# A hybrid decoder layer on eight cores: evictions, loads and casts reordered in the first tiles, and the last tile's step regrouped into halves

## What was changed

In the first tiles ACT evicts SV, q/k, SU and V of a tile before the next weight cast, where casts stood first. The load of wsT moves from before RG to after RG, with the staging slots renumbered for it, and DVE masks wsT later. The loads of the rotary tables of positions 4 to 7 move from among the ZV chunks to after the loads of w_ple. PE does sgu(3) between the two halves of out(0). On POOL, three sgm products stand ahead of the wgate loads, and r2(2), r2(3) and the cast of x of tile 4 (xt) ahead of casts of p (pt). After the sample tile DVE gates that tile before it rotates the next q. In the last step z(ZK) and z(SV) stand earlier, z(RG) stands between the two halves of the output projection of tile 15, and the transposes, their copies by ACT, the residual add of tile 15 and the matmuls of both tiles are split in halves of four row groups; the halves of tile 16's gate end one after the other.

```diff
@@ -82,8 +82,8 @@
...
 NSTG = 7
-STG_NAMES = ([("w", nb, c) for nb in W_BLOCKS[:5] for c in range(4)] + ["wsT"]
-     + [("w", nb, c) for nb in W_BLOCKS[5:] for c in range(4)])
+STG_NAMES = ([("w", nb, c) for nb in W_BLOCKS[:6] for c in range(4)] + ["wsT"]
+     + [("w", nb, c) for nb in W_BLOCKS[6:] for c in range(4)])
 PLAIN_NAMES = [("wout", k) for k in range(4, 8)] + [("wple", k) for k in range(2)] + ["wsTs", "x4"]
@@ -185,7 +185,7 @@
...
         act_s = sems("act", "sq xta wa vb sv su sg g2 qk sbf mx dump x1 th so lsq tsq tx1a tth")
-        dve_s = sems("dve", "ident xtd wd rotq rotk st6 mv svn vx sc S gst gmv ot mixa d x1 x1b th y vm km s1 sgb wsT wsTs td tx1 tx1b tg ty")
+        dve_s = sems("dve", "ident xtd wd rotq rotk st6 mv svn vx sc S gst gmv ot mixa d x1 x1b th y vm km s1 sgb wsT wsTs td tx1 tx1b tg ty lx1")
         pool_s = sems("pool", "mhalf ms rstd rms e2 dd qr kr vh ve rs sgm mixb gve grs ms2 rstd2 pt xt vx7 tms")
@@ -417,12 +417,11 @@
...
         w_chunk(ZV, c)
-        rope_load(4 + c)
-    plain("wsT", wsT_d.rearrange("p g n -> p (g n)"))
     e.dma_start(out=gn[:], in_=gn_d).then_inc(d_c["ld_gn"], 16)
...
         w_chunk(RG, c)
+    plain("wsT", wsT_d.rearrange("p g n -> p (g n)"))
     for c in range(4):
@@ -435,7 +434,11 @@
...
         plain(("wple", k), w_ple_v[:, k, :])
+    rope_load(4)
+    rope_load(5)
     p_load(1)
+    rope_load(6)
+    rope_load(7)
     plain("wsTs", wsTs_d.rearrange("p g n -> p (g n)"))
@@ -723,9 +726,9 @@
...
     out_half(0, 0)
-    out_half(0, 1)
     e.wait_ge(dve_s["mixa"], 3)
     sgu(3)
+    out_half(0, 1)
     e.wait_ge(act_s["mx"], 2)
@@ -841,15 +844,15 @@
...
     z(last, ZQ)
+    z(last, ZK)
     sgu(last - 1)
...
     gate(last - 2)
-    z(last, ZK)
+    z(last, SV)
     e.wait_ge(dve_s["mixa"], last)
...
     ple(last - 2)
-    z(last, SV)
     e.wait_ge(act_s["x1"], last - 1)
@@ -863,44 +866,69 @@
...
     sgu(last)
-    z(last, RG)
     e.wait_ge(act_s["th"], last - 1)
     out_half(last - 1, 0)
-    out_half(last - 1, 1)
-    e.wait_ge(act_s["mx"], last)
-    mixtr(last)
+    z(last, RG)
+    for k in range(8):
+        if k == 4:
+            e.wait_ge(dve_s["mixa"], last + 1)
+            for h in range(4):
+                m = e.transpose(out=PTv[:, h, :], in_=VX[s][:, h * 128:(h + 1) * 128], identity=identb[:])
+            m.then_inc(pe_s["mxt"], 1)
+        m = e.matmul(out=gb(og(last - 1) + 1), lhsT=A[sl(last - 1)][:, k, :], rhs=wout[:, k, 512:1024], start=(k == 0), stop=(k == 7))
+    m.then_inc(pe_s["out"], 1)
+    e.wait_ge(act_s["sg"], last + 1)
     e.wait_ge(act_s["mx"], last + 1)
-    e.wait_ge(act_s["sg"], last + 1)
-    e.wait_ge(act_s["g2"], last + 1)
-    for n in range(2):
-        for k in range(8):
-            m = e.matmul(out=ZZ[:, n * 512:(n + 1) * 512], lhsT=A[s][:, k, :], rhs=wout[:, k, n * 512:(n + 1) * 512], start=(k == 0), stop=(k == 7))
+    for n in (1, 0):
+        if n == 0:
+            e.wait_ge(pool_s["mixb"], last + 1)
+            for h in range(4):
+                m = e.transpose(out=PTv[:, 4 + h, :], in_=KRB[s][:, h * 128:(h + 1) * 128], identity=identb[:])
+            m.then_inc(pe_s["mxt"], 1)
+            e.wait_ge(act_s["g2"], last + 1)
+        for k in range(4):
+            e.matmul(out=ZZ[:, n * 512:(n + 1) * 512], lhsT=A[s][:, k, :], rhs=wout[:, k, n * 512:(n + 1) * 512], start=(k == 0), stop=False)
+    e.wait_ge(act_s["mx"], last + 2)
+    for n in (1, 0):
+        for k in range(4, 8):
+            m = e.matmul(out=ZZ[:, n * 512:(n + 1) * 512], lhsT=A[s][:, k, :], rhs=wout[:, k, n * 512:(n + 1) * 512], start=False, stop=(k == 7))
         m.then_inc(pe_s["tout"], 1)
-    x1tr(last - 1)
-    e.wait_ge(dve_s["d"], last)
-    e.wait_ge(act_s["x1"], last)
-    for k in range(8):
-        e.matmul(out=gb(og(last - 1)), lhsT=A[sl(last - 1)][:, k, :], rhs=wgate[:, k, 0:512], start=(k == 0), stop=(k == 7))
+    q = last - 1
+    e.wait_ge(dve_s["lx1"], 3)
+    for k in range(4):
+        m = e.transpose(out=PTv[:, k, :], in_=QK[sl(q)][:, k, :], identity=identb[:])
+    m.then_inc(pe_s["x1t"], 1)
     e.wait_ge(dve_s["mixa"], last + 1)
...
     ple(last - 1)
-    e.wait_ge(dve_s["tx1b"], 1)
+    e.wait_ge(dve_s["lx1"], 4)
+    e.wait_ge(act_s["x1"], last)
+    for n in range(2):
+        for k in range(4):
+            e.matmul(out=gb(og(q) + n), lhsT=A[sl(q)][:, k, :], rhs=wgate[:, k, n * 512:(n + 1) * 512], start=(k == 0), stop=False)
+        if n == 0:
+            e.wait_ge(dve_s["lx1"], 6)
+            for k in range(4, 8):
+                m = e.transpose(out=PTv[:, k, :], in_=QK[sl(q)][:, k, :], identity=identb[:])
+            m.then_inc(pe_s["x1t"], 1)
+    e.wait_ge(act_s["x1"], last + 1)
+    for n in range(2):
+        for k in range(4, 8):
+            m = e.matmul(out=gb(og(q) + n), lhsT=A[sl(q)][:, k, :], rhs=wgate[:, k, n * 512:(n + 1) * 512], start=False, stop=(k == 7))
+        if n == 0:
+            e.wait_ge(dve_s["tx1b"], 1)
+            for k in range(4):
+                m = e.transpose(out=PTv[:, k, :], in_=QK[s][:, k, :], identity=identb[:])
+            m.then_inc(pe_s["tx1"], 1)
+    m.then_inc(pe_s["gate"], 1)
+    e.wait_ge(dve_s["td"], 1)
+    e.wait_ge(act_s["tx1a"], 1)
     for k in range(4):
+        e.matmul(out=ZZ[:, 0:512], lhsT=A[s][:, k, :], rhs=wgate[:, k, 0:512], start=(k == 0), stop=False)
+    e.wait_ge(dve_s["tx1b"], 2)
+    for k in range(4, 8):
         m = e.transpose(out=PTv[:, k, :], in_=QK[s][:, k, :], identity=identb[:])
     m.then_inc(pe_s["tx1"], 1)
-    for k in range(8):
-        m = e.matmul(out=gb(og(last - 1) + 1), lhsT=A[sl(last - 1)][:, k, :], rhs=wgate[:, k, 512:1024], start=(k == 0), stop=(k == 7))
-    m.then_inc(pe_s["gate"], 1)
-    e.wait_ge(dve_s["td"], 2)
-    e.wait_ge(act_s["tx1a"], 1)
-    for mm in range(2):
-        for k in range(4):
-            e.matmul(out=ZZ[:, mm * 512:(mm + 1) * 512], lhsT=A[s][:, k, :], rhs=wgate[:, k, mm * 512:(mm + 1) * 512], start=(k == 0), stop=False)
-        if mm == 0:
-            e.wait_ge(dve_s["tx1b"], 2)
-            for k in range(4, 8):
-                m = e.transpose(out=PTv[:, k, :], in_=QK[s][:, k, :], identity=identb[:])
-            m.then_inc(pe_s["tx1"], 1)
     e.wait_ge(act_s["th"], last)
@@ -908,10 +936,13 @@
...
     e.wait_ge(act_s["tx1a"], 2)
-    for mm in range(2):
-        for k in range(4, 8):
-            m = e.matmul(out=ZZ[:, mm * 512:(mm + 1) * 512], lhsT=A[s][:, k, :], rhs=wgate[:, k, mm * 512:(mm + 1) * 512], start=False, stop=(k == 7))
-        m.then_inc(pe_s["tgate"], 1)
+    for k in range(4, 8):
+        m = e.matmul(out=ZZ[:, 0:512], lhsT=A[s][:, k, :], rhs=wgate[:, k, 0:512], start=False, stop=(k == 7))
+    m.then_inc(pe_s["tgate"], 1)
+    e.wait_ge(dve_s["td"], 2)
+    for k in range(8):
+        m = e.matmul(out=ZZ[:, 512:1024], lhsT=A[s][:, k, :], rhs=wgate[:, k, 512:1024], start=(k == 0), stop=(k == 7))
+    m.then_inc(pe_s["tgate"], 1)
 
@@ -1029,37 +1060,37 @@
...
         w_cast(SV, c)
-    w_cast(SU, 0)
     sv(0)
     qk(0)
+    w_cast(SU, 0)
     sv(1)
+    qk(1)
     w_cast(SU, 1)
-    qk(1)
     w_cast(SU, 2)
-    w_cast(SU, 3)
     sv(2)
     qk(2)
+    w_cast(SU, 3)
     sv(3)
+    qk(3)
     w_cast(ZV, 0)
+    su(0)
     w_cast(ZV, 1)
+    su(1)
     w_cast(ZV, 2)
-    qk(3)
-    su(0)
-    su(1)
+    su(2)
     w_cast(ZV, 3)
-    su(2)
     su(3)
+    vb(0)
     w_cast(RG, 0)
-    vb(0)
+    vb(1)
     w_cast(RG, 1)
-    vb(1)
+    sbf(0)
     w_cast(RG, 2)
-    sbf(0)
+    vb(2)
     w_cast(RG, 3)
-    vb(2)
-    w_cast(SG, 0)
     sbf(1)
     vb(3)
+    w_cast(SG, 0)
     w_cast(SG, 1)
@@ -1071,12 +1102,12 @@
...
     sbf(3)
+    sg(2)
     mx(0)
     plain(("wout", 5), wout[:, 5, :], 1.0)
-    sg(2)
     sg(3)
+    plain(("wout", 7), wout[:, 7, :], 1.0)
     mx(1)
-    plain(("wout", 7), wout[:, 7, :], 1.0)
     dump(0)
@@ -1127,18 +1158,22 @@
...
     sg(last)
-    g2(last)
     q = last - 1
...
                      accum_out=ssq2(q) if n == 0 else sc_(q, 62, 63)).then_inc(act_s["lsq"], 1)
-    mx(last)
+        if n == 0:
+            g2(last)
+        e.wait_ge(pe_s["mxt"], last + 1 + n)
+        e.activation(out=A[s][:, 4 * n:4 * n + 4, :], in_=PTv[:, 4 * n:4 * n + 4, :], func=AF.Copy).then_inc(act_s["mx"], 1)
+    for i, n in enumerate((1, 0)):
+        e.wait_ge(pe_s["tout"], i + 1)
+        e.activation(out=flat(QK[s][:, 4 * n:4 * n + 4, :]), in_=ZZ[:, n * 512:(n + 1) * 512], func=AF.Square,
+                     accum_out=ssq2(last) if i == 0 else sc_(last, 62, 63)).then_inc(act_s["tsq"], 1)
     for n in range(2):
-        e.wait_ge(pe_s["tout"], n + 1)
-        e.activation(out=flat(QK[s][:, 4 * n:4 * n + 4, :]), in_=ZZ[:, n * 512:(n + 1) * 512], func=AF.Square,
-                     accum_out=ssq2(last) if n == 0 else sc_(last, 62, 63)).then_inc(act_s["tsq"], 1)
-    x1(last - 1)
+        e.wait_ge(pe_s["x1t"], last + n)
```

(59 more changed lines are left out.)

## The program it belongs to

```python
h = rms_norm(x, norm_pre)
z = h @ w_in                       # 1024 -> 3584: seven blocks of 512
su, sv = gelu(z[SU]), gelu(z[SV]); sg = z[SG]
v = layer_norm(sv)                 # spatial gating: a masked 128x128 mix of positions per group
a = silu(sg) * (su * (tril(w_s) @ v + b_s))
q, k = rotary(z[ZQ]), rotary(z[ZK]) * 128 ** -0.5
o, s_final = retention(q, k, z[ZV], s0)     # 4 heads of 128, chunks of 128, decayed state
b = silu(z[RG]) * group_norm(o)
x1 = x + rms_norm(concat(a, b) @ w_out)
y = x1 + sigmoid(x1 @ w_ple_gate) * (p @ w_ple_proj)
```

## Where the time went without the edit

| what | us |
|---|---|
| median of 3 runs | 439.54 (439.34 to 441.88) |
| the profiled execution's own time | 441.33 |
| span of the profile, slowest core | 439.8 |
| spans of all cores | 436.9 to 439.8 |
| PE busy | 398.8 (91% of the span) |
| DVE busy | 299.6 (68%) |
| ACT busy | 229.9 (52%) |
| POOL busy | 227.9 (52%) |

### Profiler output for the unedited kernel

How to read it: one execution, slowest core, us unless ns; L and a number is a source line. 1 busy time by engine, 2 the same in 40 slices (tenths; PEclk the granted TensorE clock), 3 DMA queues, 4 the chain that set the end, 5 groups by cost and what they waited for, 6 DMA issues and landing times.

```text
span 439.8 us, 8396 instructions; the slowest of 8 cores (436.9 to 439.8 us)
## 1 busy us (share of the span) xinstructions
PE 398.8 (91%) x2437; PEld 202.5 (46%) x2484; DVE 299.6 (68%) x607; ACT 229.9 (52%) x306; POOL 227.9 (52%) x319
## 2 busy tenths in 40 slices
PE   2889779879998999999899999999999999999975
PEld 1434344434453544545454554445454555454432
DVE  1398769757847485948867576768594848575755
ACT  3546756544554554545364555556464647374432
POOL 1294228743456769673637363745545464535520
PEclk9999999999999999999999999999999999999998
DMA  7999999994273785926263645546344220110202
GB/s 200 320 319 306 299 292 215 224 230 131 98 223 114 139 117 110 147 64 177 88 187 103 183 130 149 164 126 186 108 133 98 84 75 35 61 37 0 74 0 98
DMA packets 49420, 64.22 MB, mean 146 GB/s; under 512 B 11488, under 2 KB 32992, under 8 KB 49376
## 3 DMA queue, kind: packets, MB, share of 16 engines
q1 hardware_dynamic: 39296, 58.43, 43.7%
q0 software_dynamic: 10080, 5.24, 9.8%
HBM read 55.28 MB, written 13.63 MB: 157 GB/s over the span
## 4 chain that ended last, share of the span: by engine, by line
PE 63%; issue 8%; DMA 8%; POOL 7%; DVE 6%; ACT 4%; SPq 2%; DVEq 0%; POOLq 0%; ACTq 0%
PE ps_z L528 29%; PE ps_g L601 12%; PE ps_g L617 8%; DMA s_stage<-w_in 6%; PE ps_g L626 3%; DMA s_xst<-w_in 2%; POOL s_su L1606 1%; POOL s_stat L1619 1%; PE ps_t L607 1%; PE ps_g L662 1%; POOL s_kr L1611 1%; POOL s_stage L1633 1%; PE ps_g L510 1%; PE ps_z L877 1%; PE ps_t L587 1%
## 5 line engine op out<-in xcount | busy, mean ns | idle before, releaser
L528 PE MATMUL ps_z<-s_win,s_xt 128*128 128x512 bf16 x922 | 219.9, 381 | 11.0 <-ACT s_win L924 3.6
L528 PEld LDWEIGHTS ps_z<-s_win,s_xt 128*128 128x128 bf16 x952 | 89.4, 98 | 111.4 <-issue 18.0
L601 PE MATMUL ps_g<-s_wout,s_xt 128*128 128x512 bf16 x248 | 58.9, 379 | 2.7 <-ACT s_xt L998 1.5
L617 PE MATMUL ps_g<-s_wgate,s_xt 128*128 128x512 bf16 x232 | 53.5, 379 | 0.7 <-issue 0.2
L1204 DVE TENSOR_TENSOR s_tmp<-ps_z,s_rope 128x512 f32<-128x512 f32 x34 | 23.4, 688 | 22.7 <-PE ps_z L528 22.7
L601 PEld LDWEIGHTS ps_g<-s_wout,s_xt 128*128 128x128 bf16 x256 | 24.0, 98 | 28.9 <-issue 3.4
L1600 POOL TENSOR_SCALAR s_stat<-s_stat 128x1 f32<-128x1 f32 x17 | 8.4, 496 | 54.3 <-DVE s_stat L1215 54.3
L617 PEld LDWEIGHTS ps_g<-s_wgate,s_xt 128*128 128x128 bf16 x240 | 22.5, 97 | 25.2 <-issue 0.2
L998 ACT ACTIVATE s_xt<-ps_t 128x1024 bf16<-128x1024 bf16 x17 | 17.4, 1024 | 31.1 <-PE ps_t L589 31.1
L1014 ACT ACTIVATE s_ba<-ps_g 128x1024 f32<-128x1024 f32 x16 | 16.4, 1023 | 31.8 <-PE ps_g L617 30.7
L1244 DVE TENSOR_TENSOR s_sc<-ps_g,s_dd 128x512 bf16<-128x512 f32 x16 | 11.0, 690 | 32.2 <-PE ps_g L548 32.2
(11 more groups left out here) (148 smaller groups left out, 693.1 us busy)
## 6 DMA issues: line engine op xcount, KB each, us to landing
s_x<-x SPq DMA_DIRECT2D x17, 512.0 KB, 7.2
s_stage<-w_in SPq DMA_DIRECT2D x17, 512.0 KB, 12.6
yp<-s_x SPq DMA_DIRECT2D x15, 512.0 KB, 3.4
s_xst<-xT SPq DMA_DIRECT2D x13, 512.0 KB, 7.9
s_ba<-w_in SPq DMA_DIRECT2D x7, 512.0 KB, 11.8
s_stage<-st SPq DMA_DIRECT2D x10, 256.0 KB, 5.4
ss_out<-s_stage SPq DMA_DIRECT2D x10, 256.0 KB, 3.0
s_rope<-rope SPq DMA_DIRECT2D x17, 128.0 KB, 9.6
```

The costliest lines, as they stand in the source:

```text
L528: m = e.matmul(out=zb(pos, nb), lhsT=A[sl(pos)][:, k, :], rhs=win[:, k, nb * 512:(nb + 1) * 512], start=(k == 0), stop=(k == 7))
L601: m = e.matmul(out=gb(og(pos) + n), lhsT=A[sl(pos)][:, k, :], rhs=wout[:, k, n * 512:(n + 1) * 512], start=(k == 0), stop=(k == 7))
L617: m = e.matmul(out=gb(gg(pos) + n), lhsT=A[sl(pos)][:, k, :], rhs=wgate[:, k, n * 512:(n + 1) * 512], start=(k == 0), stop=(k == 7))
```

## A guess before measuring

TensorE was taken as the limit through most of the execution, so only its waits can be won: 4 us at the start plus 2.7 at the end, less 0.5 for new waits, takes 439.5 to 433.3 us (range 430.0 to 437.5).

## Timing with the edit

Run time went down by 1.4%.

| what | before | after |
|---|---|---|
| median of the runs, us | 439.75 (4 runs, 439.34 to 441.88) | 434.2 (4 runs, 432.31 to 435.65) |
| ratio after to before | | 0.9856, 95% interval 0.982 to 0.9893 |
| the profiled execution's own time, us | 441.33 | 434.43 |
| span of the profile, slowest core, us | 439.8 | 432.8 |
| spans of all cores, us | 436.9 to 439.8 | 430.0 to 432.8 |

A forecast was written before the change was run, and what follows sets the result against it.

The forecast's parts named there:

- term for the start: First 100 us, weights loading and being cast: of 5.9 us and some shorter waits, 4 us won.
- The last step: Last step and end of the span: 2 us of waits plus 0.7 us at the end, 2.7 us in all.
- 2 us were counted for the waits: Last step: split copies and filled gaps take 2 us of TensorE's waits before the last output projection and the gate.
- 0.7 for the end: After the gate's first half: its tanh and adds run under the second half's matmuls, 0.7 us more.
- The steady steps: Steps between the start and the last step: stay as they are.
- waits of 1.84 and 2.60 us: Start, before ZV's first matmul and the first state product: go nearly whole with ScalarE's evictions ahead of its casts.
- earlier transfers of RG and SG: Start: RG comes 1 MB and SG 0.5 MB earlier, some 3 and 1.7 us.
- the transfers set the pace: Start, once the evictions stand ahead of the casts: transfers set the pace, at roughly 300 GB/s.

The follow-up runs named there:

- GpSimd's order back: Changed kernel with GpSimd's products and wgate loads of the first tiles in the order of the kernel before; 434.43 us, 0.9871 of the kernel before.
- cast later: Changed kernel with VectorE's cast of the fifth row group of w_out behind tile 1's gated product; 433.74 us, 0.9832 of the kernel before.

## Looking back

### Why the prediction was right, and what was right in it by chance

**The time.** 433.3 us were forecast, with 430.0 to 437.5 as the range; 434.2 us were measured, 1.4% under the kernel before. That the sum came so near is in part luck: its term for the start was 2.5 us too large, and the 2.1 us of the middle, which it did not have, and 0.5 us in the last step made up for that.

**The cause.** The gain is made in three places that do not depend on each other. In the traces (medians of eight cores) the last step and the end are 3.2 us shorter, the middle 2.1 us, the start 1.5 us, together 6.8 of the 7.0 us by which the span fell (437.5 to 430.5; medians do not add up exactly). The largest part is the last step: put alone into the kernel before, it gave 3.3 us of span and a time of 0.9931. TensorE no longer stands 1.61 us before the last output projection and 1.27 us before the gate; by the program, the halved transposes and copies let its matmuls start on what is ready. The tanh of the first half runs under the last eight matmuls and its adds begin there, so that 4.9 us instead of 5.5 remain after the last one.

**The last step was forecast at 2.7 us and gave 3.2.** The mechanism was right; 2 us were counted for the waits, where 2.7 came, and 0.7 for the end, where 0.55 came. The forecast knew only the two waits of 1.61 and 1.27 us. Three more, 1.4 us together, behind the last tile's rotation (for its rotated k, q/k copy and decayed v) went with them, and 1.2 us of new ones came for VectorE. Which of these the earlier z blocks won and which the halves was not tried apart.

**The steady steps were forecast as unchanged and gave 2.1 us.** That is the step missing from the sum. Between tiles 5 and 9 TensorE stood twice, 2.9 us together, before the product with p, waiting for VectorE's gated product of the tile before. Two orders of the change removed both: GpSimd takes the group-norm power of tile 4 before the norm chain of tile 5, and after the sample tile VectorE gates before it rotates. With these two orders put back, both waits returned, and the stretches took 46.97 and 50.01 us, as in the kernel before. The page of before shows where they stood: TensorE's row has eight tenths in two slices of the middle (counted from 0, slices 12 and 19, around 142 and 215 us) and nine in all others from slice 9 to 37. The prediction did not look there.

**The start was forecast at 4 us and gave 1.5.** The forecast counted on ScalarE's evictions ahead of its casts to remove TensorE's waits of 1.84 and 2.60 us, and on earlier transfers of RG and SG. The waits went, and the first spatial product comes 2.3 us earlier (77.9 to 75.6 us); 0.8 us of that is lost again before tile 4. Two things were wrong in that step.
- It credited ScalarE's evictions ahead of the casts. With ScalarE's old order put back and the loads left moved, both waits stay away on all eight cores (0.4 us or less each), the first spatial product comes at 75.6 us all the same, and tile 4 starts at 110.3 us, 1.9 earlier than in the changed kernel (112.2); over all executions of both the difference is 1.15 us of span. So the moved loads, with the small moves on the other engines, are worth 3.4 us (113.7 to 110.3), and ScalarE's new order takes 1 to 2 of them back. With the loads put back and ScalarE's new order kept, the first state product comes early too (57.9 us for 59.7), but tile 4 starts at 118.3 us in the traced execution and near 116 us in four others, by their spans: the evictions of RG then stand behind casts of SG that wait for their transfer. That the transfers set the pace was right, and it is the larger half of the start.
- It missed a wait that grows. In the changed order ScalarE evicts the third SG tile before it copies the first mixed tile and casts w_out, so GpSimd's products of tiles 1 and 2 run without a gap (2.50 us). VectorE's cast of a row group of w_out, which takes 0.75 us by itself and took 1.73 to 2.22 us in the kernel before, then takes 3.76 us, and ends 0.55 us after the second product. The gated product of tile 1 stands behind that cast, and TensorE waits 2.37 us for it (0.82 before, on core 0). Right after that wait its clock is granted at half (1.2 GHz) for 3.41 us on seven of eight cores (on the eighth it fell earlier, behind a wait of 2.01 us): eight matmuls take 3.16 us instead of 1.89 on core 0, and the stretch from the first spatial product to tile 4 36.6 us instead of the 35.8 of the eighth core. With the cast moved behind the gated product, tile 4 starts at 110.1 us and six cores keep the full clock.

**A reading that misled.** The two waits of 1.84 and 2.60 us were read on the slowest core. On the other seven the wait of 2.60 us, before the first state product, was 0.38 to 1.71 us, on five of them under 0.4, and the one of 1.84 us was 0.2 to 1.9 us. A sum made from the slowest core's waits says too much for a start that differs by 3 us between cores (tile 4 at 113.0 to 116.1 us).

**Stays open.** Which single place in ScalarE's order costs the 1 to 2 us was not tried; that it is the earlier eviction of the third SG tile is read from the timelines alone. Nor was any of the small moves on PE, VectorE and GpSimd in the start tried without the moved loads, so their share in the 3.4 us is not shown. No run had ScalarE's old order together with the later cast.

### What to carry to other kernels

Give each stretch of a pipelined kernel its own mark (one instruction of each tile) and compare stretch by stretch over all cores: behind tile 4 they agreed here to a few tenths of a microsecond and told apart orders that the times could not. The start differed by 3 us and more between cores, and in one kernel by 2 us between the traced execution and the others, so for a start look at the spans of all executions too. Before an eviction is put ahead of a cast or a load, look at what its result sets going on GpSimd, and whether VectorE has a cast from SBUF to do there on the way to something that TensorE needs. While weights were still arriving, moving back loads that are needed later was worth more here than the order of the engine that casts them: the wsT and rotary loads, up to 1 MB ahead of RG and SG, cost 6.1 us at tile 4 in the traced execution and 4.2 us of span over all executions. And look for the slices of a row that are one tenth under their neighbours: two of them marked two waits worth 2 us here.

### What the runs showed of the hardware

- **VectorE's casts wait for gaps in GpSimd's work.** The same cast (float32 to bf16, 128x1024, both in SBUF) took 0.75 us with GpSimd idle at its start, even where GpSimd began a product 0.24 to 0.37 us later; 1.73 to 2.23 us where GpSimd was computing at its start and ended a product 1.18 to 1.67 us on (kernel before, last step alone, GpSimd's order back), and 1.0 us where that product ended 0.45 us on (cast later); 2.54 us in the changed kernel with ScalarE's old order; and 3.76 us with two in a row. Wherever it was held up it ended 0.55 us after the product or the pair. The Trainium skill (SBUF — State Buffer, section "Who interferes with whom") says that VectorE in a two-port mode and GpSimd exclude each other for a whole instruction, whichever issues first. The exclusion agrees with the traces; the order does not quite, since the cast's record begins at 77.28 us, 0.7 us ahead of the first of the two products (77.99 us), while GpSimd, since 0.1 us, was issuing a load. Such an issue need not hold a cast up: with the cast later, the second one began 0.55 us into such an issue and took 0.74 us. GpSimd and VectorE on core 0 of the changed kernel:

```profile
77.18 0.79 POOL L1601 DMA_DIRECT2D s_wgate<-w_gate  x1
77.28 3.76 DVE L1202 TENSOR_SCALAR s_wout<-s_stage,s_gn 128x1024 bf16<-128x1024 f32 x1
...
77.99 2.50 POOL L1655 TENSOR_TENSOR s_su<-s_su,s_tmp 128x512 f32<-128x512 f32 x2
```

- **A wait of TensorE between dense stretches can cost more than itself.** The clock fell to 1.2 GHz for 3.41 us right behind waits of 2.37 us (changed kernel), 2.76 us (GpSimd's order back), 2.01 us (changed kernel, core 4), and 3.35 and 2.07 us (cast later, two cores); behind waits of 1.1 and 1.6 us in these places it did not. A wait of 2.60 us on core 0 of the kernel before and one of 2.77 us on two cores with GpSimd's order back brought no fall, and with the two middle orders back, where the start is that of the changed kernel, the same wait of 2.33 to 2.38 us brought it on five cores and not on three. So the length of the wait alone does not decide it. The windows of core 0 show the price, first of the changed kernel, then with ScalarE's order back (PE busy, PEld, DVE, ACT, POOL, PEclk, DMA share, GB/s):

```profile
82.00:90.00 8.00, 7.25 (x51) 4.10 (x53) 5.07 (x10) 2.34 (x4) 3.20 (x3) 0.79 1.05 224
```

```profile
82.00:90.00 8.00, 6.72 (x55) 3.75 (x57) 4.70 (x10) 4.83 (x7) 5.95 (x7) 1.00 1.06 209
```

In the same 8 us TensorE is busy for longer at the lower clock (7.25 against 6.72 us) and gets fewer matmuls done (51 against 55). The Trainium skill (TensorE: Matmul & The Clock Gate, Part 1) has the same two levels, 1.2 and 2.4 GHz, and says that activity releases the lower one; the traces agree with the levels, and two cores of the changed kernel show a third one besides, 0.81 of the full clock for 4.67 us from 55.5 us on.
